# A hybrid encoder layer on one core: query projections from split operands, and where the joined rows are made

## The chip, the cores and the metric

The kernel runs on one core of a Trainium2 chip. The time is the device time of one execution in microseconds (us). PE is the matrix engine (TensorE), DVE the vector engine (VectorE), ACT the scalar engine (ScalarE), POOL is GpSimd and SP the engine that issues most transfers (SyncE). Each engine works through its own list of instructions in the order in which the program gives them, and waits on semaphores where the program says so.

## The reference

One layer on 1024 tokens of width 1024, all in float32. The combined projection gives all head groups their inputs; the change touches the queries of the attention group (`c_q`, 512 columns).

```
h = RMSNorm(x) * norm1_g
z = h @ W_in          # columns: a_x a_g | b_q b_k | b_v b_g | b_a | c_q | c_k c_v
y_a = RG-LRU(a_x, a_g)                    # gates, scan over time, gelu, norm
y_b = GLA(b_q, b_k, b_v, b_g, b_a)        # decay = cumsum(log_sigmoid(b_a @ wa2 + ba)/16) per chunk of 64
y_c = attention(c_q, c_k, c_v)            # per head RMSNorm, rope, window of two chunks, sinks
x = x + concat(y_a, y_b, y_c) @ W_out
x = x + MoE(RMSNorm(x) * norm2_g)         # 4 groups x 8 experts, top 2 of the best group
```

## The kernel before

The kernel is written by hand with one program per engine; nothing is scheduled by a tool. Tokens are handled in 8 tiles of 128 (t = 0..7), the width in 8 blocks of 128 (k = 0..7). The order around the change is the written order of each engine's program.

**Split operands.** A float32 value is kept as a rounded part (`_hi`, type fp32r) and a rest (`_lo`), and a product is the sum of three matmuls, hi by hi, hi by lo and lo by hi. The normalized rows, transposed, are `hT_hi` and `hT_lo`; the weights of the first projections are split too (`A_hi`/`A_lo`, `QK_hi`/`QK_lo`, `KVA_hi`/`KVA_lo`). A `channel_unit` or `split_unit` is one 128x512 (or 128x272) result in one PSUM bank, 24 matmuls over k. The K, V and decay-input unit of tile t is `split_unit(PROJ_KV + t, ...)`.

**Joined rows.** The query units (`unit_q`) and the V/gate units of GLA (`unit_vg`) are `token_unit`s: plain float32 matmuls of the joined rows `hT` = `hT_hi` + `hT_lo` with the weight times the norm's gain. `hT_join(t)` on DVE makes tile t of `hT` in place and signals `hT_whole`. `hT_lo` lies in the buffer `late`, and so do the results `zQ` (queries and keys) and `zVG`; that is why the results can only be written after the joins of the tiles that they cover.

**Banks.** All projection units alternate between two banks: `bank_free(u)` makes PE wait until ACT has copied out unit u-2 (`proj_out`).

**The stage in question** has three chains. PE computes K/V units 0 to 7, query unit 0, eight small transposes, query unit 1, the decay's matmul with `wa2`, query units 2 and 3, the LRU's sums of squares (matmuls with one column, line 1782), and query units 4 and 5. DVE finishes the LRU (two halves of line 1217, a scan, line 1220), then the decay chain (bias, log-sigmoid with ACT, 16 scans, differences, line 1226 to 1265), the norm and rotation of query tiles 0 and 1 (`qk_reduce`, `qk_scale`, `qk_rope`), and the four products of GLA's q and k with the exponentials (line 1280). ACT copies units out (`evac`), squares, and computes the exponentials; `qk_square(1)` waits for `qk_rope(0)` since both use one buffer. `t1(0)`, `t1_evac(0)` and `scores(0)` begin the main loop over tiles s = 0..7, in which query units 6 and 7 are computed in the passes s = 0 and 1 (`Q_AHEAD` is 6). After the loop come the output projection, the router and 32 experts.

In pass s, PE's later part ends with `o_ps`; from it run ACT's square, POOL's root, DVE's `o_ready`, DVE's maxima of the next scores, ACT's exponentials and DVE's `p_ready`, for which PE waits in the next pass.

Of the kernel before, what the change touches and what calls it, by code (L numbers as in the profile page):

```python
# [81 lines left out]
def build(nc, a, out):  # L82
    with ExitStack() as ctx:
# [90 lines left out]
        zVG = late[:, 0:NT * 512].rearrange("p (t c) -> p t c", t=NT)  # L174
        zQ = late[:, NT * 512:NT * 512 + NT * QK].rearrange("p (t c) -> p t c", t=NT)
# [206 lines left out]
        W_QK, W_KVA, W_Q, W_VG = KD + 1, KD + 2, KD + 3, KD + 4  # L382
# [350 lines left out]
        def _(act):  # L733
# [120 lines left out]
            act.wait_ge(hT_whole, NT)  # L854
            nc.scalar.copy(zQ[:, :, SWA_W:QK], zK)
            for t in range(2):
                evac_q(t)
# [11 lines left out]
            act.wait_ge(gla_na, 1)
            link(nc.scalar.activation(GB[:, 1, :], GB[:, 1, :], ACT.Exp))  # L870
            nc.scalar.activation(GB[:, 1, :], GB[:, 1, :], ACT.Ln, bias=1.0).then_inc(gla_ln, 1)
            for t in range(2, 4):
                evac_q(t)
# [13 lines left out]
            for t in range(4, Q_AHEAD):  # L887
                evac_q(t)
# [18 lines left out]
            for s in range(NT):  # L907
# [171 lines left out]
        def _(dve):  # L1079
# [30 lines left out]
            def hT_join(t):  # L1110
                dve.wait_ge(proj_ps, PROJ_KV + t + 1)
                c = slice(t * P, (t + 1) * P)
                V.tensor_tensor(hT[:, :, c], hT_hi[:, :].bitcast(F32).rearrange("p (k t) -> p k t", k=KD)[:, :, c],
                                hT_lo[:, t * D:(t + 1) * D].bitcast(F32).rearrange("p (k t) -> p k t", k=KD),
                                ALU.add).then_inc(hT_whole, 1)

# [1018 lines left out]
```

## Time and profile before

| | before |
|---|---|
| median of 3 runs | 1073.77 us (1073.01 to 1076.82) |
| the profiled execution | 1073.14 us |
| its span (first to last instruction) | 1071.4 us |
| PE busy | 985.5 us, 92% |
| DVE busy | 842.5 us, 79% |
| ACT busy | 660.0 us, 62% |
| POOL busy | 317.5 us, 30% |
| mean granted PE clock | 0.967 |

The profile's page divides the span into 40 slices of 26.8 us and gives each engine's busy tenths, and names the longest groups of instructions. The stage of the change lies between 110 and 235 us. A matmul's end is modelled and lies past the start of the next one, so its cost in a row of matmuls is read from the distance of two starts, not from its duration.

### The profile page before, as it was taken

What the parts mean: (1) busy time and instruction counts of PE and PEld (TensorE: products, weight loads), DVE (VectorE), ACT (ScalarE), POOL (GpSimd) and SP (SyncE); (2) the same over time, 40 slices, a digit from 0 to 9 for tenths busy, and PEclk for the clock granted to TensorE, in tenths of its full rate; (3) what the DMA queues carried; (4) which work ended last, traced back from release to release, by engine and by line L of the source; (5) the groups of instructions that cost most, each with busy time, mean ns of one, the idle gap of its engine ahead of it and who ended that gap; (6) DMA issues with size and microseconds to landing.
All of it is one profiled execution on the core that took longest, in us unless ns stands there. A gap on an engine that the chain in (4) does not pass through costs nothing.

```text
span 1071.4 us, 14121 instructions
## 1 busy us (share of the span) xinstructions
PE 985.5 (92%) x4840; PEld 774.0 (72%) x4840; DVE 842.5 (79%) x1015; ACT 660.0 (62%) x825; POOL 317.5 (30%) x258
## 2 busy tenths in 40 slices
PE   5999999999979999589999999999999999999930
PEld 4887754566557888478888888888888888888820
DVE  5663975589876665679899989898998899999936
ACT  6437345235452333367878787878797878787810
POOL 3000022233311222312434343544362535352000
PEclk9999999999999999789999999999999999999985
DMA  8500320000014000589999999999999999999938
GB/s 275 135 1 1 137 99 1 1 1 2 1 39 158 40 27 34 204 306 369 380 376 389 383 391 394 388 373 399 389 382 386 383 378 382 395 388 388 355 133 356
DMA packets 62708, 257.57 MB, mean 240 GB/s; under 512 B 20488, under 2 KB 22552, under 8 KB 38096
## 3 DMA queue, kind: packets, MB, share of 16 engines
q1 hardware_dynamic: 51120, 235.88, 57.5%
q0 software_dynamic: 9360, 17.03, 4.2%
q10 hardware_dynamic: 2192, 4.20, 1.0%
q8 instruction: 21, 0.34, 0.1%
q14 instruction: 15, 0.12, 0.0%
HBM read 248.98 MB, written 25.17 MB: 256 GB/s over the span
## 4 chain that ended last, share of the span: by engine, by line
PE 62%; DMA 4%; DVE 1%; ACT 1%; issue 0%; SPq 0%; POOLq 0%; DVEq 0%
PE bank L2005 32%; PE bank L2015 16%; PE bank L1968 7%; PE bank L1995 3%; DMA ring<-assignment_rows 3%; PE bank L1917 1%; PE bank L2027 1%; DMA ring<-in_moe_w_gate_dram 1%; PE bank L1906 1%; DMA hT<-xn_scratch,idx 1%; DMA assignment_rows<-zA,asg 0%; DVE late L1670 0%; DVE w_lo L1477 0%; SPq L553 0%; ACT w_hi L998 0%
## 5 line engine op out<-in xcount | busy, mean ns | idle before, releaser
L1477 DVE TENSOR_TENSOR w_lo<-ring,w_hi 128x2048 fp32r<-128x2048 f32 x192 | 436.4, 2287 | 51.7 <-ACT w_hi L998 51.1
L998 ACT CAST w_hi<-ring 128x2048 fp32r<-128x2048 f32 x192 | 368.1, 1917 | 114.6 <-DMA ring<-in_moe_w_up_dram 56.5
L2005 PE MATMUL bank<-w_hi,x_hi 128*128 128x512 f32 x512 | 204.1, 399 | 5.0 <-DVE w_lo L1477 3.6
L2005 PE MATMUL bank<-w_hi,x_lo 128*128 128x512 f32 x512 | 201.0, 393 | 0.0
L2005 PE MATMUL bank<-w_lo,x_hi 128*128 128x512 f32 x512 | 200.1, 391 | 0.0
L1731 PE MATMUL bank<-ring,hT 128*128 128x512 f32 x256 | 114.9, 603 | 0.0
L2005 PEld LDWEIGHTS bank<-w_hi,x_hi 128*128 128x128 f32 x512 | 96.9, 189 | 24.8 <-issue 4.0
L2005 PEld LDWEIGHTS bank<-w_hi,x_lo 128*128 128x128 f32 x512 | 96.7, 189 | 21.0
L2005 PEld LDWEIGHTS bank<-w_lo,x_hi 128*128 128x128 f32 x512 | 97.1, 190 | 19.4
L693 POOL COPY asgc<-asg 128x1 int32 x28 | 36.0, 1285 | 236.5 <-ACT zA L1023 236.5
L1731 PEld LDWEIGHTS bank<-ring,hT 128*128 128x128 f32 x256 | 48.1, 192 | 57.4 <-issue 56.4
L2015 PE MATMUL bank<-w_hi,h_hi 128*128 128x512 f32 x256 | 78.9, 389 | 1.7 <-DVE h_lo L1612 1.7
L2015 PE MATMUL bank<-w_hi,h_lo 128*128 128x512 f32 x256 | 78.8, 389 | 0.0
L2015 PE MATMUL bank<-w_lo,h_hi 128*128 128x512 f32 x256 | 78.8, 389 | 0.0
L674 POOL DMA_INDIRECT hT<-xn_scratch,idxc x28 | 68.2, 2436 | 23.8 <-POOL idxc L679 23.8
L688 POOL DMA_INDIRECT assignment_rows<-zA,asgc x28 | 57.9, 2068 | 24.8 <-POOL asgc L693 23.9
L2015 PEld LDWEIGHTS bank<-w_hi,h_hi 128*128 128x128 f32 x256 | 48.0, 188 | 11.8 <-DVE h_lo L1612 1.9
L1968 PE MATMUL bank<-o_hi,y_hi 128*128 128x512 f32 x128 | 53.5, 418 | 3.1 <-DVE y_lo L1314 3.1
L2015 PEld LDWEIGHTS bank<-w_lo,h_hi 128*128 128x128 f32 x256 | 48.1, 188 | 10.0
L2015 PEld LDWEIGHTS bank<-w_hi,h_lo 128*128 128x128 f32 x256 | 48.1, 188 | 10.0
L679 POOL COPY idxc<-idx 128x1 int32 x28 | 49.1, 1755 | 13.2 <-PE bank L1995 13.2
L1968 PE MATMUL bank<-o_hi,y_lo 128*128 128x512 f32 x128 | 50.9, 398 | 0.0
(324 smaller groups left out, 1628.8 us busy)
## 6 DMA issues: line engine op xcount, KB each, us to landing
ring<-in_moe_w_gate_dram SPq DMA_DIRECT2D x64, 1024.0 KB, 7.8
ring<-in_moe_w_up_dram SPq DMA_DIRECT2D x64, 1024.0 KB, 8.4
ring<-in_moe_w_down_dram SPq DMA_DIRECT2D x64, 1024.0 KB, 8.3
late<-in_x_dram SPq DMA_DIRECT2D x16, 512.0 KB, 7.6
ring<-assignment_rows SPq DMA_DIRECT2D x16, 512.0 KB, 5.8
ring<-in_w_in_dram SPq DMA_DIRECT2D x4, 1024.0 KB, 10.7
ring<-in_w_in_dram SPq DMA_DIRECT2D x2, 2048.0 KB, 9.7
ring<-in_w_out_dram SPq DMA_DIRECT2D x2, 2048.0 KB, 11.1
```

Of the source, the lines that this page charges most:

```text
L674: nc.gpsimd.indirect_dma_start(out=xg[b], out_offset=None, in_=xn_d, in_offset=bass.IndirectOffsetOnAxis(ap=at, axis=0), bounds_check=T - ...
L679: nc.gpsimd.tensor_copy(idxc[:, b, :], idx[:, bass.ds(col, 1)]).then_inc(e_col, 1)
L688: nc.gpsimd.indirect_dma_start(out=y_d, out_offset=bass.IndirectOffsetOnAxis(ap=at, axis=0), in_=yo[b], in_offset=None, bounds_check=TOPK ...
L693: nc.gpsimd.tensor_copy(asgc[:, b, :], asg[:, bass.ds(col, 1)]).then_inc(e_col, 1)
L998: nc.scalar.copy(w_hi[m][:, :], raw[m]).then_inc(e_hi, 1)
L1477: V.tensor_tensor(w_lo[m][:, :], raw[m], w_hi[m][:, :].bitcast(F32), ALU.subtract).then_inc(e_lo, 1)
L1731: last = M(bank[u % 2][:, 0:w.shape[2]], hT[:, k, t * P:(t + 1) * P], w[:, k, :], start=(k == 0), stop=(k == KD - 1))
L1906: last = nc.tensor.transpose(bank[to][:, k * P:(k + 1) * P], x2[:, t, c:c + P], ident[:, :])
L1968: last = M(bank[3 * h + part][:, :], y[t % 2][:, k * P:(k + 1) * P], w[h][:, k * BANK:(k + 1) * BANK], start=(k == ks[0] and n == 0), stop ...
L1995: last = nc.tensor.transpose(bank[2 + h][:, k * P:(k + 1) * P], xg[b][:, (4 * h + k) * P:(4 * h + k + 1) * P], ident[:, :])
L2005: last = M(bank[bk][:, :], l[b][:, xk], w[j][:, wk], start=(kk == 0 and n == 0), stop=(kk == KD - 1 and n == 2))
L2015: last = M(bank[5 + h][:, :], l[:, kk * P:(kk + 1) * P], w[m][:, k * D + h * BANK:k * D + (h + 1) * BANK], start=(kk == 0 and n == 0), sto ...
```

## The change

The query units are computed from the split operands, as the K/V units are: `q_unit(t)` is a `split_unit` with `Q_hi` and `Q_lo`. ACT makes `Q_hi` (in ring slot 1) in two rounds of four between the copies of the K/V units; DVE makes `Q_lo` (in place of the weight in ring slot 3) ahead of the LRU's last steps. The eight joins are no longer made in one row: each stands alone, further back in DVE's program, behind the step named in the diff, and waits for its tile's query unit, which now reads `hT_hi` that the join overwrites. `evac_q(t)` waits for `hT_join(t)`, and copies the tile's keys itself (128x128) in place of one copy of all keys (128x1024). On PE query unit 1 moves behind the decay's matmul. ACT's steps of the decay chain (`Exp`, `Ln`) move ahead of the LRU's squares, and the weighting of `wVG` moves behind the exponentials. The load of the second half of `w_out` into ring slot 1 waits for the last query unit. `zQ` and `zVG` change places in `late`.

```diff
@@ SP
             sp_.dma_start(wO[0].rearrange("p (k n) -> p k n", k=KD), rows(w_out, 0, 512)).then_inc(w_in_full[0], 16)
-            sp_.dma_start(wO[1].rearrange("p (k n) -> p k n", k=KD), rows(w_out, 512, 512)).then_inc(w_in_full[1], 16)
             sp_.wait_ge(lru_y, 2)
             sp_.dma_start(wVG, rows(w_in, C_BV, 512)).then_inc(w_in_full[5], 16)
+            sp_.wait_ge(proj_ps, unit_q(NT - 1) + 1)
+            sp_.dma_start(wO[1].rearrange("p (k n) -> p k n", k=KD), rows(w_out, 512, 512)).then_inc(w_in_full[1], 16)
@@ ACT
             def evac_q(t):
                 u = unit_q(t)
+                act.wait_ge(hT_whole, t + 1)
+                nc.scalar.copy(zQ[:, t, SWA_W:QK], zK[:, t, :])
                 evac(u, ...)
-                if hf == 0:
-                    act.wait_ge(w_in_full[4], 16)
-                    gained(ring[:, 3, :], ring[:, 3, :], 512)
-            for t in range(2, 6):
+            def Q_round(k0):
+                for k in range(k0, k0 + 4):
+                    c = slice(k * SWA_W, (k + 1) * SWA_W)
+                    nc.scalar.mul(Q_hi[:, c], ring[:, 3, c], g1[:, k:k + 1]).then_inc(w_by_act, 1)
+            for t in range(2, 4):
                 evac_kv(t)
+            act.wait_ge(w_in_full[4], 16)
+            Q_round(0)
+            evac_kv(4)
+            Q_round(4)
+            evac_kv(5)
@@ ACT, in the main loop
-                if s + Q_AHEAD < NT:
-                    evac_q(s + Q_AHEAD)
...
                 nc.scalar.activation(ysq[:, :, :], bank[2][:, :].rearrange("p (n k) -> p n k", n=4),
                                      ACT.Square).then_inc(yc_sq, 1)
+                if s + Q_AHEAD < NT:
+                    evac_q(s + Q_AHEAD)
@@ DVE
-            for t in range(NT):
-                hT_join(t)
+            for k in range(KD):
+                c = slice(k * SWA_W, (k + 1) * SWA_W)
+                dve.wait_ge(w_by_act, W_KVA + k + 1)
+                V.scalar_tensor_tensor(Q_lo[:, c], ring[:, 3, c], g1[:, k:k + 1], Q_hi[:, c].bitcast(F32), ALU.mult,
+                                       ALU.subtract).then_inc(w_by_dve, 1)
+            def hT_join(t):
+                dve.wait_ge(proj_ps, unit_q(t) + 1)
...
+                if j == 0:
+                    hT_join(0)          # between the halves of the LRU
+            hT_join(1)                  # behind gla_na
             qk_reduce(0)
+            hT_join(2)
             qk_scale(0)
...
+            hT_join(3)                  # behind gla_b
             qk_rope(0)
             qk_reduce(1)
...
+            hT_join(4)
             qk_scale(1)
...
             qk_rope(1)
+            hT_join(5)
...
+                if s + Q_AHEAD < NT:    # main loop, behind o_ready
+                    hT_join(s + Q_AHEAD)
@@ PE
+            def q_unit(t):
+                split_unit(unit_q(t), (Q_hi, Q_lo), SWA_W, t, first=W_KVA if t == 0 else None)
...
-            pe.wait_ge(w_by_act, W_Q)
-            token_unit(unit_q(0), wQ, 0).then_inc(proj_ps, 1)
+            q_unit(0)
```

What stands in the engines' lists at the two places that matter most:

On DVE, from the LRU's last steps (`zA`, `uc`) to the scale of query tile 0. Before, the joins are the row with x8:

```order
L1113 TENSOR_TENSOR hT<-hT_hi,hT_lo 128x8x128 x8
L1217 TENSOR_TENSOR zA<-zA,ring 128x1024
L1218 SCALAR_TENSOR_TENSOR uc<-ring,zA 128x1024
L1220 TENSOR_TENSOR zA<-uc,zA 128x1024
L1217 TENSOR_TENSOR zA<-zA,ring 128x1024
L1218 SCALAR_TENSOR_TENSOR uc<-ring,zA 128x1024
L1220 TENSOR_TENSOR zA<-uc,zA 128x1024
L1226 TENSOR_SCALAR ring<-bank,ba 128x512 x2
L1227 SCALAR_TENSOR_TENSOR ring<-ring 128x1024
L1231 TENSOR_REDUCE qst<-sqs 128x10
L1237 TENSOR_TENSOR late<-late,qst 128x640
```

Now, up to the third join:

```order
L1223 SCALAR_TENSOR_TENSOR Q_lo<-ring,g,Q_hi 128x512 x8
L1234 TENSOR_TENSOR zA<-zA,ring 128x1024
L1235 SCALAR_TENSOR_TENSOR uc<-ring,zA 128x1024
L1237 TENSOR_TENSOR zA<-uc,zA 128x1024
L1228 TENSOR_TENSOR hT<-hT_hi,hT_lo 128x8x128
L1234 TENSOR_TENSOR zA<-zA,ring 128x1024
L1235 SCALAR_TENSOR_TENSOR uc<-ring,zA 128x1024
L1237 TENSOR_TENSOR zA<-uc,zA 128x1024
L1245 TENSOR_SCALAR ring<-bank,ba 128x512 x2
L1246 SCALAR_TENSOR_TENSOR ring<-ring 128x1024
L1228 TENSOR_TENSOR hT<-hT_hi,hT_lo 128x8x128
L1251 TENSOR_REDUCE qst<-sqs 128x10
```

The eight joins in a row have given way to the eight rests of the weight, and single joins stand among the steps of the LRU and of the decay.

On ACT, from the squares of query tile 0 (`sqs`) to the decay's exponentials (the four 128x1024 activations behind the third table load). Before:

```order
L862 ACTIVATE sqs<-late 128x640
L868 ACTIVATE zA<-zA 128x1024 x2
L870 ACT_TABLE_LOAD
L870 ACTIVATE ring<-ring 128x1024
L871 ACT_TABLE_LOAD
L871 ACTIVATE ring<-ring 128x1024
L781 COPY late<-bank 128x2x4x64 x2
L862 ACTIVATE sqs<-late 128x640
L766 ACTIVATE ring<-ring,g 128x512 x8
L879 ACT_TABLE_LOAD
L879 ACTIVATE ring<-ring 128x1024
```

Now:

```order
L877 ACTIVATE ring<-ring 128x1024
L790 COPY late<-kT 128x128
L784 COPY late<-bank 128x2x4x64
L881 ACTIVATE zA<-zA 128x1024 x2
L790 COPY late<-kT 128x128
L784 COPY late<-bank 128x2x4x64
L872 ACTIVATE sqs<-late 128x640
L886 ACT_TABLE_LOAD
L886 ACTIVATE ring<-ring 128x1024
```

Two copies of query units (2 and 3) stood ahead of the second square before; now units 1 and 2 do, and the copy of unit 3 stands behind all exponentials. The eight weightings of `wVG` (line 766) are gone from ahead of them.

## Rows read from the trace of the kernel before

**Rows 1.** PE, in order of time: start us, us, line, count
```profile
122.66 7.03 PE L1731 MATMUL bank<-ring,hT 128*128 128x512 f32 x16
130.40 7.03 PE L1731 MATMUL bank<-ring,hT 128*128 128x512 f32 x16
137.37 1.98 PE L1775 MATMUL bank<-ring,wa 16*128 16x512 f32 x4
...
153.11 3.63 PE L1782 MATMUL bank<-ones,zA 128*128 128x1 f32 x32
156.60 15.68 PE L1731 MATMUL bank<-ring,hT 128*128 128x512 f32 x32
...
174.04 0.66 PE L1817 MATMUL bank<-kT,uc 64*128 64x64 f32 x8 [1.10 <-ACT kdt L899]
```

**Rows 2.** ACT while PE computes split units of 128x512 (idle, releaser)
```profile
79.59 0.59 ACT L781 COPY zG<-bank 128x512 f32<-128x512 f32 x1 [4.85 <-PE bank L1710]
80.08 5.02 ACT L766 ACTIVATE ring<-ring,g 128x512 f32<-128x512 f32 x8
```

**Rows 3.** DVE before 100 us, groups by form: count, busy us, mean ns
```profile
L1132 DVE SCALAR_TENSOR_TENSOR A_lo<-ring,g,A_hi 128x512 fp32r<-128x512 f32 x8 | 5.4, 745 | 0.0
```

**Rows 4.** DVE, in order of time, the stage of the change
```profile
118.68 9.17 DVE L1113 TENSOR_TENSOR hT<-hT_hi,hT_lo 128x1024 f32<-128x1024 f32 x8
127.76 1.22 DVE L1217 TENSOR_TENSOR zA<-zA,ring 128x1024 f32<-128x1024 f32 x1
...
136.06 1.22 DVE L1220 TENSOR_TENSOR zA<-uc,zA 128x1024 f32<-128x1024 f32 x1
138.53 0.75 DVE L1226 TENSOR_SCALAR ring<-bank,ba 128x512 f32<-128x512 f32 x1 [1.24 <-PE bank L1775]
...
140.24 1.23 DVE L1227 SCALAR_TENSOR_TENSOR ring<-ring 128x1024 f32<-128x1024 f32 x1
...
144.66 0.82 DVE L1237 TENSOR_TENSOR late<-late,qst 128x640 f32<-128x640 f32 x1 [2.46 <-POOL qst L606]
145.40 1.22 DVE L1256 SCALAR_TENSOR_TENSOR ring<-ring 128x1024 f32<-128x1024 f32 x1
...
153.39 0.69 DVE L1265 TENSOR_SCALAR ring<-ring 128x1024 f32<-128x1024 f32 x1
...
162.97 0.82 DVE L1237 TENSOR_TENSOR late<-late,qst 128x640 f32<-128x640 f32 x1 [3.21 <-POOL qst L606]
164.81 5.18 DVE L1280 SCALAR_TENSOR_TENSOR ring<-ring,zG 128x1024 f32<-128x1024 f32 x4 [1.02 <-ACT ring L879]
...
172.65 0.27 DVE L1284 MEMSET zG<- 128x256 f32 x1
```

**Rows 5.** ACT, in order of time, the same stage
```profile
113.78 0.27 ACT L792 COPY kT<-bank 128x128 f32<-128x128 f32 x1 [2.52 <-PE bank L1722]
...
144.26 1.06 ACT L871 ACTIVATE ring<-ring 128x1024 f32<-128x1024 f32 x1
...
156.78 0.74 ACT L862 ACTIVATE sqs<-late 128x640 f32<-128x640 f32 x1 [2.88 <-DVE late L1251]
...
162.43 1.28 ACT L879 ACT_TABLE_LOAD   x1
...
167.93 0.57 ACT L781 COPY late<-bank 128x512 f32<-128x512 f32 x1
172.32 0.59 ACT L781 COPY late<-bank 128x512 f32<-128x512 f32 x1 [3.82 <-PE bank L1731]
```

**Rows 6.** DVE in the main loop, first maxima of pass 1
```profile
199.79 0.68 DVE L1329 TENSOR_REDUCE sst<-bank 128x4 f32<-128x512 f32 x1
```

**Rows 7.** PE in the main loop, end of pass 0 and pass 1
```profile
193.12 0.71 PE L1881 MATMUL bank<-zG,ring 128*64 128x256 f32 x4
...
206.33 1.09 PE L1858 MATMUL bank<-ident,zA 128*128 128x128 f32 x8 [0.35 <-DVE zA L1347]
```

**Rows 8.** One stretch: us, PE busy (x), granted PE clock, DMA share, GB/s
```profile
158.00:159.00 1.00, 1.00 (x2) 0.50 0.00 0
```

More of the change, by code:

```diff
@@ L173, in build @@
         x2 = xs
-        zVG = late[:, 0:NT * 512].rearrange("p (t c) -> p t c", t=NT)
-        zQ = late[:, NT * 512:NT * 512 + NT * QK].rearrange("p (t c) -> p t c", t=NT)
+        zQ = late[:, 0:NT * QK].rearrange("p (t c) -> p t c", t=NT)
+        zVG = late[:, NT * QK:NT * QK + NT * 512].rearrange("p (t c) -> p t c", t=NT)
         ri = ring[:, 4, :].rearrange("p (n t) -> p n t", n=4)
@@ L226, in build @@
         KVA_lo = over("KVA_lo", ring_at + 2 * SLOT_B, KD * (256 + GLA_R))
+        Q_hi = over("Q_hi", ring_at + SLOT_B, KD * SWA_W)
+        Q_lo = over("Q_lo", ring_at + 3 * SLOT_B, KD * SWA_W)
         o_hi = [over(f"o_hi{h}", ring_at + (3 + h) * SLOT_B, KD * BANK) for h in range(2)]
@@ L381, in build @@
         PROJ_ALL = 36
-        W_QK, W_KVA, W_Q, W_VG = KD + 1, KD + 2, KD + 3, KD + 4
+        W_QK, W_KVA, W_Q, W_VG = KD + 1, KD + 2, 2 * KD + 2, 2 * KD + 3
         ROWS_X = 2 * NT
@@ L853, in _ @@
                                bank[4 + hf][0:GLA_R, :]).then_inc(aT_out, 1)
[L854 to L857, printed above, removed]
+            evac_q(0)
             def qk_square(t):
+                act.wait_ge(proj_out, unit_q(t) + 1)
                 if t >= 1:
@@ L862, in qk_square @@
                 nc.scalar.activation(sqs[:, :], zQ[:, t, :], ACT.Square).then_inc(qk_sq, 1)
-            act.wait_ge(proj_out, PROJ_Q + 1)
             qk_square(0)
+            act.wait_ge(gla_na, 1)
+            link(nc.scalar.activation(GB[:, 1, :], GB[:, 1, :], ACT.Exp))
+            nc.scalar.activation(GB[:, 1, :], GB[:, 1, :], ACT.Ln, bias=1.0).then_inc(gla_ln, 1)
+            evac_q(1)
             for j in range(2):
@@ L868, in _ @@
                 nc.scalar.activation(zA[:, j, :], zA[:, 2 + j, :], ACT.Square).then_inc(lru_ysq, 1)
[L869 to L873, printed above, removed]
+            evac_q(2)
             qk_square(1)
-            act.wait_ge(w_in_full[5], 32)
-            gained(ring[:, 4, :], ring[:, 4, :], 512)
             act.wait_ge(gla_b, 1)
@@ L885, in _ @@
             nc.scalar.activation(GB[:, 1, :], GB[:, 1, :], ACT.Exp, scale=1.0 / GLA_TAU).then_inc(gla_exp, 1)
-            for t in range(4, Q_AHEAD):
-                evac_q(t)
+            evac_q(3)
+            act.wait_ge(w_in_full[5], 32)
+            for k in range(KD):
+                c = slice(k * 512, (k + 1) * 512)
+                last = nc.scalar.mul(ring[:, 4, c], ring[:, 4, c], g1[:, k:k + 1])
+                if k == 3:
+                    evac_q(4)
+            last.then_inc(w_by_act, 1)
+            evac_q(5)
             def t1_evac(t):
@@ L1108, in hT_rest @@
                                 hT_tile(hT_hi[:, :].bitcast(F32), t, h), ALU.subtract).then_inc(rows_lo, 1)
[L1110 to L1115, printed above, removed]
             for t in range(4):
@@ L1212, in _ @@
                                        ALU.mult).then_inc(lru_m2, 1)
-            for t in range(NT):
-                hT_join(t)
+            for k in range(KD):
+                c = slice(k * SWA_W, (k + 1) * SWA_W)
[4 more added lines that the diff above has]
+                dve.wait_ge(proj_ps, unit_q(t) + 1)
+                c = slice(t * P, (t + 1) * P)
+                V.tensor_tensor(hT[:, :, c], hT_hi[:, :].bitcast(F32).rearrange("p (k t) -> p k t", k=KD)[:, :, c],
+                                hT_lo[:, t * D:(t + 1) * D].bitcast(F32).rearrange("p (k t) -> p k t", k=KD),
+                                ALU.add).then_inc(hT_whole, 1)
             for j in range(2):
@@ L1712, in channel_unit, with split_unit @@
                 last.then_inc(proj_ps, 1)
-            def split_unit(u, w, n, t):
+            def q_unit(t):
+                split_unit(unit_q(t), (Q_hi, Q_lo), SWA_W, t, first=W_KVA if t == 0 else None)
+            def split_unit(u, w, n, t, first=None):
                 bank_free(u)
                 for k in range(KD):
+                    if first is not None:
+                        pe.wait_ge(w_by_dve, first + k + 1)
                     x_hi_ = hT_hi[:, k * T + t * P:k * T + (t + 1) * P]
@@ L1771, in _ @@
                     last.then_inc(aT_ps, 1)
-            token_unit(unit_q(1), wQ, 1).then_inc(proj_ps, 1)
             for hf in range(2):
@@ L1776, in _ @@
                   start=True, stop=True).then_inc(alpha_ps, 1)
-            for t in range(2, 4):
-                token_unit(unit_q(t), wQ, t).then_inc(proj_ps, 1)
+            for t in range(1, 4):
+                q_unit(t)
             pe.wait_ge(lru_ysq, 2)
@@ L1785, in _ @@
             for t in range(4, Q_AHEAD):
-                token_unit(unit_q(t), wQ, t).then_inc(proj_ps, 1)
+                q_unit(t)
             def t1(t):
@@ L1861, in _ @@
                 if s + Q_AHEAD < NT:
-                    token_unit(unit_q(s + Q_AHEAD), wQ, s + Q_AHEAD).then_inc(proj_ps, 1)
+                    q_unit(s + Q_AHEAD)
                 pe.wait_ge(proj_out, unit_vg(s) + 1)
@@ L1955, in _ @@
                     if t == 0:
-                        pe.wait_ge(w_by_dve, W_KVA + 4 * h + 4)
+                        pe.wait_ge(w_by_dve, W_Q + 4 * h + 4)
                     if t >= 1:
```

## The prediction

> **What bounds the kernel now.** I read the order of time on PE first, since PE carries most of the work. From the last K/V unit to the end of query unit 5, PE has no pause at all: unit 0 starts at 122.66, the last two units run from 156.60 for 15.68 us, and the first pause is the 1.10 us before the first scores at 174.04, spent on ACT's copies of `t1_evac(0)` [rows 1]. So here PE sets the time, and the reader is to see that a cheaper query unit would shorten this stretch one for one if nothing else stood close behind. The second reading is how close. DVE ends the second rotation at 172.65 [rows 4], only half a microsecond after PE's unit 5, and is itself a chain. ACT's square of tile 1 starts at 156.78 when DVE's rotation of tile 0 releases it, and the exponentials, a table load first, run from 162.43 to the copy at 167.93 [rows 5]. Two chains with almost no slack lie under the one that is cut. Third, the main loop: in pass 1 PE waits 0.35 us for DVE's probabilities [rows 7], and DVE begins the maxima for them at 199.79 without any idle time ahead, straight behind `o_ready` [rows 6]. That chain starts from PE's last matmuls of pass 0 (193.12, 0.71 long, [rows 7]), so in the loop too, two things bound together.
>
> **The price of a unit.** A plain unit is the distance of starts, 137.37 - 130.40 = 6.97 us [rows 1]. A split unit of 128x512 is read from ACT, which copies one out and waits for the next: 4.85 idle and 0.59 of copy give 5.44 us [rows 2]. The new unit has the same 24 matmuls of 512 columns, only rows and weights change roles; I take 5.45. Gain per unit 1.52, eight units 12.2 us of PE work.
>
> **The new preparations.** `Q_hi` is eight ACT operations, 5.02 us in all [rows 2], in two rounds of 2.5. Each stands where ACT idled 2.52 us waiting for a K/V unit [rows 5], so I cost them at nothing; without that cover they would delay the copies of K/V units by up to 2.5 each, and PE has two banks in between. `Q_lo` is the form of `A_lo`: 5.4 us for eight [rows 3]. It stands where the joins took 9.17 [rows 4]: from 118.7 to 124.1. PE needs its first part at 122.66 and each next one 0.68 later, which DVE just delivers. Gain for DVE here 3.7 us, to be given back by eight single joins of 1.2 each (9.17/8 = 1.15 in a row, a little more alone). The load of `w_out`'s second half is needed after the loop; moved behind unit 7 it has some 100 us: nothing.
>
> **The new order, step by step** (times on the clock of the trace before).
> PE: unit 0 from 122.66 to 128.1. Transposes 0.8 (130.40 - 122.66 is 7.74, of which the unit is 6.9), 128.9. The decay's matmul stood behind unit 1, which covered ACT's copy of the transposes; that cover is gone. I estimate 0.4 of wait (nothing to 1). The matmul takes 1.98 [rows 1]: 131.3. Units 1 and 2: 136.75 and 142.2.
> DVE: first LRU half from 124.1; two halves take 127.76 to 137.28, so 4.8 each [rows 4]: 128.9. Join 0: 130.1. Second half: 134.8. Bias and minimum, 2.8 without their waits (138.53 to 141.47 [rows 4]): 137.6, which is 3.9 earlier than before. This is the part moved forward. Join 1: 138.8, reduction of tile 0, 0.7 (141.47 to 144.66 less the idle 2.46): 139.5. POOL answers 2.46 later [rows 4]. But **join 2 stands here and waits for unit 2, until 142.2**. It ends at 143.4, the scale at 144.2. ACT's `Ln` is ready 3.85 after the minimum (141.47 to 145.32 [rows 4, 5]), so at 141.5, and not last. The decay chain, 145.40 to 154.08 [rows 4], is 8.7: 152.9. Join 3: 154.1. Rotation of tile 0, 2.7: 156.8. Before, that point was 156.74. The 3.9 have been spent: 2.4 on joins 2 and 3, the rest on the wait for unit 2 and join 1.
> ACT: copies unit 1 at 141.5 (0.59 and a key copy of 0.27 [rows 5]), so unit 3 starts on time at 142.2 and ends at 147.65. LRU sums 3.5 [rows 1]: 151.15. Unit 4: 156.6, or 158.3 at the lower clock (below). But ACT stands at the square of tile 1 until 156.8, as before, and unit 3 is copied behind the exponentials: square 0.7, then the 5.5 us of 162.43 to 167.93 [rows 5], to 163.0, copy to 163.9. **PE is idle from about 158 to 163.9**, for want of a bank. Unit 5: 169.4, or 171.3 with a low clock.
> DVE: join 4 fits into the 3.21 that it waits for POOL [rows 4]. Scale of tile 1 ends at 163.8, now without the 1.02 wait for ACT: products 5.1 (168.9), rotation 2.74 (171.65), join 5 (172.85). ACT then copies unit 5 (173.7), and `t1_evac(0)` takes until the scores as before, 172.91 to 174.04 = 1.1 [rows 1, 5]: scores at 174.8, **0.8 later than before**. The six units ahead of the loop, 9.1 us cheaper, move its start not at all forward.
> Main loop: pass 0 gains 1.52 of unit 6, and join 6 puts 1.2 between `o_ready` and the maxima, which DVE begins at once today [rows 6]; the same in pass 1. `evac_q` needs the join, but stands behind ACT's last work of the pass. Net 0.3 each.
> Sum: +0.8 - 2x1.52 + 2x1.2 = **+0.2 us**. The profiled run took 1073.14, so 1073.3; its three runs' median lies 0.6 above it. I say 1073.5.
>
> **The clock.** Behind the LRU's sums, 32 matmuls of one column in 3.63 us, two plain units took 15.68 instead of 13.94 [rows 1], and the granted clock was 0.50, the lower of 2.4 and 1.2 GHz [rows 8]: 1.7 us lost. A pause of 5.9 us should do the same to unit 5, which has 2.2 us of slack to join 5, so it costs nothing in the sum.
> The Trainium skill ("TensorE: Matmul & The Clock Gate", on HAM oscillation) says that the gate closes the clock after pauses of PE and that each burst then starts cold. By it the change is worse than the sum of its matmuls; the trace's rows around the one-column matmuls agree.
>
> **The rivals.**
> 1. *The clock falls again at the start of the loop.* Between unit 5 (171.3) and the scores (174.8) PE has only the small transposes. Before, the pause was 1.10 and the clock stayed. If it falls, the first VG unit loses 1.7 on the path: 1075.2. For: PE does little there, and the one-column matmuls ahead of unit 4 did lower it [rows 1, 8]. Against: no row shows it behind a pause of this kind, and the one before, 1.10, was a third as long. By the Trainium skill's rule (same page and section) this is the likelier course; its figure would be the same 1075.2. Chance 0.28.
> 2. *Faster: PE remains the bound.* If the waits on DVE and ACT are shorter than I string them, all eight units count: 1073.1 - 12.2 = 1060.9. For: PE never paused before. Against: unit 3 cannot leave its bank before the exponentials, and DVE's chain from 142 to 172 has 2 us of waits in it at most. From half of it (6 us) it would be seen. Chance 0.08.
> 3. *The joins in the loop are hidden.* Then only the units count there: +0.8 - 3.0 gives 1070.9. Against: maxima directly behind `o_ready` [rows 6]. Chance 0.12.
> 4. *Slower: a clock that stays low.* If it stays at half from the pause at 158 into the loop, unit 5 takes 10.9, to 174.8; join, copies and scores follow, to 178.0, so +4.0, and the first VG unit adds 1.7: 1078.8. It decides once unit 5 ends past 171.65. Chance 0.08.
> Forecast as summed, with a range of its own from 1071.5 to 1074.8: 0.44.
>
> **How the numbers follow.** The measurement can tell about 0.5%, 5.4 us, from no change. Cases 1, 3 and the forecast lie within it; half of the doubt in step lengths (1 or 2 us each way) goes over the edge in no case but 2 and 4. Faster 0.09, same 0.82, slower 0.09. The range, 1068.5 to 1078.0, holds forecast, 1 and 3, and part of 4.
>
> **What the profile after would show.** Query units 5.45 apart; DVE idle about 2.6 us ahead of join 2; the square of tile 1 within a microsecond of 156.8; PE idle 5 to 6 us ahead of unit 5, waiting for an ACT copy; join 5 near 172 and scores 174 to 175.5; in pass 1 a wait for the probabilities of 1 to 1.6 instead of 0.35. If the scores of pass 0 start before 171, or unit 3 leaves its bank before 160, my chain is wrong. If the distance of query units is not near 5.45, the price is.

## The result

| | before | after |
|---|---|---|
| median of 20 runs each | 1075.01 us (1072.76 to 1079.20) | 1080.24 us (1075.90 to 1083.84) |
| ratio, with its 95% interval | | 1.0043 [1.0031, 1.0055] |
| the profiled execution | 1073.14 us | 1081.83 us |
| its span | 1071.4 us | 1080.1 us |
| mean granted PE clock | 0.967 | 0.956 |

The change makes the kernel slower by 0.43%, 4.6 us by the ratio, just inside the 0.5% that I had set as the bound for "no change". Neither kernel is near the predicted 1073.5: the 20 runs of the kernel before have their median 1.2 us above the three-run median that the prediction stood on, and the kernel after lies past the top of the range (1078.0).

PE's busy time in the page of after shows little of what was saved:

```profile
PE 982.3 (91%) x4904; PEld 790.6 (73%) x4904; DVE 848.1 (79%) x1023; ACT 660.3 (61%) x832; POOL 324.0 (30%) x258
```

Eight units that are 1.52 us shorter should take 12.2 us from the 985.5 of before; it fell by 3.2. In the stage alone (A and B below) it fell by 4.9, from 171.0 to 166.1, as some 12 us more of PE's busy time there are at the lower clock, at which matmuls take up to twice as long. Outside the stage it rose by 1.7.

**Where the time went.** I divide the stage into A, from the first of the joins in a row (before, 118.68) or the first `Q_lo` that took their place (after, 117.74) on DVE to the first scores, and B, from there to the transposes of the probabilities in the seventh pass (s = 6), where all query units are long done. Before, A is 55.36 and B 119.83 us, together 175.19. After, they are 57.28 and 121.92, together 179.20: **4.0 us more**, 1.9 in A and 2.1 in B. A second profile of each kernel gives 175.14 and 179.33, so this repeats to 0.2 us. The rest of the 8.7 us between the two profiled spans doesn't repeat. The stage starts 0.9 us earlier after the change, the stretch from B to the start of the last expert matmul is 2.65 longer (735.42 and 738.07), and from there to the end it is 3.0 more (42.1 and 45.1). In the second pair of profiles these two stretches are 1.1 and 3.3 us shorter after the change, and over thirteen profiles they lie between 734.3 and 739.1 and between 42.1 and 47.5 without an order by kernel (the expectation of after_again below counts the last stretch from 0.7 us earlier).

PE after, in order of time (to compare with [rows 1, 7]; start, us, engine, line, tiles, count, idle time before and its releaser; the split matmuls of a query unit follow one another, here the first of units 3 and 5):

```profile
127.18 1.03 PE L1798 MATMUL bank<-ident,zAV 128*16 128x128 f32 x8
128.44 1.98 PE L1804 MATMUL bank<-ring,wa 16*128 16x512 f32 x4 [0.23 <-ACT ring L864]
...
135.93 0.39 PE L1753 MATMUL bank<-Q_hi,hT_hi 128*128 128x512 f32 x1
...
141.37 0.39 PE L1753 MATMUL bank<-Q_hi,hT_hi 128*128 128x512 f32 x1
...
146.81 4.16 PE L1811 MATMUL bank<-ones,zA 128*128 128x1 f32 x32
...
163.12 0.61 PE L1753 MATMUL bank<-Q_hi,hT_hi 128*128 128x512 f32 x1 [3.90 <-ACT late L784]
...
170.30 0.60 PE L1828 MATMUL bank<-ident,late 128*128 128x128 f32 x4
...
175.02 1.12 PE L1846 MATMUL bank<-kT,uc 64*128 64x64 f32 x8 [3.90 <-ACT kdt L913]
175.90 1.20 PE L1843 MATMUL bank<-kT,uc 64*128 64x128 f32 x8
177.03 8.81 PE L1762 MATMUL bank<-ring,hT 128*128 128x512 f32 x16
...
207.55 0.65 PE L1828 MATMUL bank<-ident,late 128*128 128x128 f32 x4 [0.96 <-DVE late L1271]
...
209.64 1.09 PE L1887 MATMUL bank<-ident,zA 128*128 128x128 f32 x8 [0.35 <-DVE zA L1371]
```

The reader is to see the distance of two units, 141.37 - 135.93 = 5.44, as priced, and then that the saved time turns into two waits of 3.90 us, one for ACT ahead of unit 5 and one ahead of the scores. Behind the second, the scores (175.02 to 177.03, 2.01) and the first VG unit (177.03 to the next row at 185.67, 8.64) are slow.

The granted clock around them (us, busy share and count of PE, PEld, DVE, ACT and POOL, PE clock, DMA share, GB/s), to compare with [rows 8]:

```profile
155.00:156.00 1.00, 1.00 (x4) 0.81 (x3) 0.91 (x3) 0.00 (x0) 0.00 (x0) 0.50 0.00 0
164.00:165.00 1.00, 1.00 (x4) 0.81 (x3) 1.00 (x2) 1.00 (x3) 1.00 (x1) 0.50 0.00 0
174.00:175.00 1.00, 0.00 (x0) 0.01 (x1) 0.06 (x1) 0.87 (x4) 0.00 (x0) 0.50 0.00 0
179.00:180.00 1.00, 1.00 (x3) 0.48 (x2) 0.04 (x1) 1.00 (x8) 0.00 (x0) 0.50 0.00 0
181.00:182.00 1.00, 1.00 (x4) 0.52 (x3) 0.34 (x2) 0.59 (x5) 0.00 (x0) 1.00 0.00 0
```

PE stands still from 171.1 to 175.0, the clock falls to the lower level at 173.6, and returns at 180.4. The fall behind the one-column matmuls is there as before (155), now 6.8 us long instead of 3.4, and there is a third one of 3.4 us at the end of the wait ahead of unit 5 (164).

DVE after (to compare with [rows 4, 6]), and the same engine's line for the four products:

```profile
117.74 5.38 DVE L1223 SCALAR_TENSOR_TENSOR Q_lo<-ring,g,Q_hi 128x512 fp32r<-128x512 f32 x8
...
135.18 1.23 DVE L1246 SCALAR_TENSOR_TENSOR ring<-ring 128x1024 f32<-128x1024 f32 x1
...
141.57 1.23 DVE L1228 TENSOR_TENSOR hT<-hT_hi,hT_lo 128x1024 f32<-128x1024 f32 x1 [3.30 <-PE bank L1753]
142.71 0.82 DVE L1257 TENSOR_TENSOR late<-late,qst 128x640 f32<-128x640 f32 x1
...
162.62 0.83 DVE L1257 TENSOR_TENSOR late<-late,qst 128x640 f32<-128x640 f32 x1 [2.14 <-POOL qst L609]
163.37 6.08 DVE L1303 SCALAR_TENSOR_TENSOR ring<-ring,zG 128x1024 f32<-128x1024 f32 x4
...
172.02 1.22 DVE L1228 TENSOR_TENSOR hT<-hT_hi,hT_lo 128x1024 f32<-128x1024 f32 x1
```

```profile
L1303 DVE SCALAR_TENSOR_TENSOR ring<-ring,zG x4: 1218/1392/2308, 163.4 to 168.1; 128x1024 f32<-128x1024 f32 x4
```

Join 2 waits 3.30 for unit 2; join 5 comes at 172.02. The four products take 6.08 us where they took 5.18 [rows 4]; one of them lasts 2308 ns against a least of 1218 (the columns are least, median and most). Beside it the gain of tile 1 on POOL, after and then before:

```profile
163.53 2.20 POOL L613 TENSOR_TENSOR late<-late,qg 128x512 f32<-128x512 f32 x1 [0.94 <-DVE late L1257]
```

```profile
163.87 1.27 POOL L610 TENSOR_TENSOR late<-late,qg 128x512 f32<-128x512 f32 x1 [0.94 <-DVE late L1237]
```

Before, DVE's wait of 1.02 us for ACT [rows 4] let most of POOL's operation pass (it ends 0.3 us into DVE's first product); after, that wait is gone, POOL begins 0.16 us into DVE's first product, lasts 2.20 instead of 1.27, and DVE's second product stretches to 2.31. The Trainium skill ("SBUF — State Buffer", SBUF: two separate sides) says that an operation of DVE with two SBUF inputs and one of GpSimd that reads SBUF take a shared port in turns, each holding it for its whole instruction. This trace agrees: POOL's extra 0.93 is about what was left of the first product (1.0), and DVE's second ends (166.8) about one product's length behind POOL's end (165.7).

ACT after (to compare with [rows 5]):

```profile
156.04 0.74 ACT L872 ACTIVATE sqs<-late 128x640 f32<-128x640 f32 x1 [12.43 <-DVE late L1271]
156.79 1.28 ACT L886 ACT_TABLE_LOAD   x1
...
162.49 0.58 ACT L784 COPY late<-bank 128x512 f32<-128x512 f32 x1
...
173.27 0.30 ACT L790 COPY late<-kT 128x128 f32<-128x128 f32 x1 [4.60 <-DVE hT L1228]
```

The copy that frees unit 3's bank comes at 162.49, behind all exponentials; and ACT waits 4.60 us for join 5 before it may copy unit 5, on which the scores hang.

### The profile page after: what moved, and what is told of

It reads as the page before. It is cut to its first block, busy times and chain, and to the rows that moved or that the text cites. A ratio compares the mean times of both kernels' runs of the same rounds, so it can differ in the third digit from the quotient of the medians.

```text
span 1080.1 us, 14264 instructions
## 1 busy us (share of the span) xinstructions
PE 982.3 (91%) x4904; PEld 790.6 (73%) x4904; DVE 848.1 (79%) x1023; ACT 660.3 (61%) x832; POOL 324.0 (30%) x258
## 3 DMA queue, kind: packets, MB, share of 16 engines
q1 hardware_dynamic: 51120, 235.88, 57.3%
## 4 chain that ended last, share of the span: by engine, by line
PE 61%; DMA 4%; DVE 1%; ACT 1%; issue 0%; SPq 0%; POOLq 0%; DVEq 0%
PE bank L2034 32%; PE bank L2044 16%; PE bank L1997 7%; DMA ring<-assignment_rows 3%; PE bank L2024 3%; PE bank L1946 1%; PE bank L2056 1%; DMA ring<-in_moe_w_gate_dram 1%; PE bank L1935 1%; DMA hT<-xn_scratch,idx 1%; DMA assignment_rows<-zA,asg 0%; DVE late L1696 0%; DVE w_lo L1503 0%; SPq L556 0%; ACT w_hi L1012 0%
## 5 line engine op out<-in xcount | busy, mean ns | idle before, releaser
L691 POOL DMA_INDIRECT assignment_rows<-zA,asgc x28 | 64.2, 2295 | 24.8 <-POOL asgc L696 23.0
L1762 PE MATMUL bank<-ring,hT 128*128 128x512 f32 x128 | 58.7, 613 | 0.0
L1997 PE MATMUL bank<-o_lo,y_hi 128*128 128x512 f32 x128 | 51.2, 400 | 0.0
```

The source lines that it names most:

```text
L691: nc.gpsimd.indirect_dma_start(out=y_d, out_offset=bass.IndirectOffsetOnAxis(ap=at, axis=0), in_=yo[b], in_offset=None, bounds_check=TOPK ...
L1762: last = M(bank[u % 2][:, 0:w.shape[2]], hT[:, k, t * P:(t + 1) * P], w[:, k, :], start=(k == 0), stop=(k == KD - 1))
L1997: last = M(bank[3 * h + part][:, :], y[t % 2][:, k * P:(k + 1) * P], w[h][:, k * BANK:(k + 1) * BANK], start=(k == ks[0] and n == 0), stop ...
```

## The experiments

The theory after the result: PE's saved time is lost to two chains, DVE with joins and rotation ahead of `t1_evac(0)`, and ACT's exponentials; and the pause that this leaves on PE ahead of the scores lowers the clock at the start of the loop. Its main rival was that the clock falls there for another reason (the split matmuls themselves, or something that stays from 155), and that the loop is longer through the joins alone. The expectations use A and B as above; "pass 7" in them is the seventh pass. Each ratio is against runs of the kernel before on the same chip, whose medians lie between 1074.96 and 1075.58 us.

| kernel | A | B | PE's wait ahead of the scores | median, us | ratio to before |
|---|---|---|---|---|---|
| before | 55.36 | 119.83 | 1.10 | 1075.01 | 1 |
| before_again | 55.37 | 119.77 | 1.10 | 1074.59 | 0.9982 [0.9962, 1.0003] |
| after | 57.28 | 121.92 | 3.90 | 1080.24 | 1.0043 [1.0031, 1.0055] |
| after_again | 57.27 | 122.06 | as after | 1078.43 | 1.0021 [1.0001, 1.0041] |
| e1_fill | 58.21 | 119.33 | filled | 1077.82 | 1.0021 [1.0003, 1.0039] |
| e2_swap | 54.47 | 119.36 | 1.10 | 1076.19 | 1.0003 [0.9981, 1.0024] |
| e3_joins_late | 58.61 | 121.00 | 3.18 | 1078.63 | 1.0034 [1.0017, 1.0051] |
| e4_join2 | 56.07 | 122.01 | 3.51 | 1077.12 | 1.0018 [0.9998, 1.0038] |
| e6_three_small | 53.67 | 118.03 | 1.10 | 1071.99 | 0.9954 [0.9931, 0.9976] |
| e5_reordered | 48.68 | 117.91 | 1.10 | 1069.24 | 0.9930 [0.9905, 0.9955] |
| e5_again | 48.70 | 118.84 | 1.10 | 1068.04 | 0.9932 [0.9914, 0.9950] |
| e7_sums_spread | 45.60 | 122.32 | 1.10 | 1068.61 | 0.9938 [0.9918, 0.9959] |
| e8_before_sums | 58.36 | 121.71 | 1.10 (3.83 ahead of the transposes) | 1081.70 | 1.0063 [1.0039, 1.0088] |

A and B are from one profile each. They repeat to 0.2 us for before and after, and to 0.9 for e5; the medians carry the scatter of all later stages.

**e1_fill: the pause filled with matmuls.** PE computes 16 more products whose result nobody uses, between the transposes and the scores.

```diff
+            for k in range(16):
+                M(bank[7][:, :], hT_hi[...], Q_hi[...])
             pe.wait_ge(w_by_act, W_VG)
```

> The changed kernel, with 16 extra split matmuls of 128x512 (3.6 us of PE work, their result unused) between the transposes of tile 0 and the first scores, where PE now waits 3.9 us for ACT and its clock falls to half. Two stretches are compared: A, from the first part of Q_lo on DVE to the first scores, 57.3 us in the changed kernel; B, from the first scores to the transposes of the probabilities of pass 7, 121.9 us (119.8 in the kernel before). Theory, the clock costs 2.6 us there (1 in the scores, 1.7 in the first VG unit): A stays 57.3, B falls to 119.3, the granted clock is 1.00 through the first VG unit, the whole 2.6 us faster than the changed kernel. Rival, the loop is late only because its start is late: B stays at 121.9 with matmuls of full speed in the first VG unit making no difference later, since DVE's chain takes over.

PE of e1_fill, from unit 5, and the clock of one us each in unit 4, in the wait ahead of unit 5 and in the first VG unit:

```profile
162.99 0.79 PE L1753 MATMUL bank<-Q_hi,hT_hi 128*128 128x512 f32 x1 [7.07 <-ACT late L784]
...
175.83 0.66 PE L1846 MATMUL bank<-kT,uc 64*128 64x64 f32 x8
...
176.92 7.13 PE L1762 MATMUL bank<-ring,hT 128*128 128x512 f32 x16
```

```profile
151.00:152.00 1.00, 1.00 (x6) 0.82 (x5) 0.97 (x3) 0.00 (x0) 0.00 (x0) 1.00 0.00 0
159.00:160.00 1.00, 0.00 (x0) 0.00 (x0) 1.00 (x1) 0.97 (x2) 0.91 (x2) 0.50 0.00 0
178.00:179.00 1.00, 1.00 (x4) 0.45 (x3) 0.87 (x6) 0.30 (x2) 0.00 (x0) 1.00 0.00 0
```

No wait ahead of the scores, full clock, scores in 1.09 and the VG unit in 6.97 (176.92 to 183.89). B falls by 2.6 us, and this although every other instruction of the loop is that of after. The rival that the split matmuls lower the clock falls here: 16 more of them keep it up.

A grows by 0.9, against the expectation. In this profile the clock did not fall behind the one-column matmuls, so unit 4 ended early; PE then waited 7.07 us for ACT, and the clock fell in that wait instead, at 158.9, and stayed low for 10.2 us. Counted from the stage's start, unit 5 ended 1.3 us later than in after, and the added matmuls with it. So the fall behind the one-column matmuls, which all other profiles with these in a row have, is not certain.

**e2_swap: the copy of unit 5 behind `t1_evac(0)`.**

```diff
-            evac_q(5)
             t1_evac(0)
+            evac_q(5)
```

> The changed kernel with ACT's t1_evac(0) ahead of its copy of query unit 5, which waits for join 5. Theory, the wait for join 5 is what holds the first scores and with it opens the pause in which the clock falls: A 57.3 to 54.6 (the scores then follow the transposes at once), the pause shrinks from 3.9 to some 1.2, the clock stays up and B is 119.3; 5.3 us faster than the changed kernel in all, about 1075. Rival, DVE has to be done anyway (join 5, then the expansion of q) before the scores are of use: B grows by what A loses.

```profile
173.14 0.66 PE L1846 MATMUL bank<-kT,uc 64*128 64x64 f32 x8 [1.10 <-ACT kdt L912]
...
174.23 7.13 PE L1762 MATMUL bank<-ring,hT 128*128 128x512 f32 x16
```

```profile
176.00:177.00 1.00, 1.00 (x4) 0.47 (x3) 0.74 (x6) 0.43 (x3) 0.00 (x0) 1.00 0.00 0
```

These are PE and the clock of e2_swap. The scores no longer hang on join 5; the wait is the 1.10 of before, the clock stays up, A falls by 2.8 and B by 2.6. So the join in front of `t1_evac(0)` is what makes the pause, and the pause is what lowers the clock: two different ways of removing it (e1, e2) give B 119.33 and 119.36. Against before's 119.83 that leaves -0.5 for units and joins of the loop, where I had -0.6.

**e3_joins_late: joins 6 and 7 a pass later.** They leave their place behind `o_ready` for one behind the squares' reduction.

```diff
-                if s + Q_AHEAD < NT:
-                    hT_join(s + Q_AHEAD)      # behind o_ready
...
+                if 1 <= s <= NT - Q_AHEAD:
+                    hT_join(s - 1 + Q_AHEAD)  # behind qk_reduce(s + 2)
```

> The changed kernel with joins 6 and 7 moved from behind o_ready to DVE's place ahead of the state's products of the next pass; the copies of query units 6 and 7 wait for join 4 only, which is all that the cells under them need, and the copies of VG units wait for joins 5 to 7. In pass 1 DVE idles 5.6 us at that place, in pass 2 hardly. Theory, each join between o_ready and the maxima costs its 1.15 on the chain that sets the pass: B 121.9 to 120.7, since join 6 becomes free and join 7 still costs. Rival, PE bounds the passes 0 and 1 and the joins are hidden: B unchanged at 121.9.

From the transposes of one pass to those of the next, passes 0 to 1 take 21.32 us instead of 22.45 and passes 1 to 2 21.37 instead of 22.52: a join costs 1.13 and 1.15 where the change put it. But pass 0 is 0.47 longer to its transposes (12.17 to 12.64): in this profile 6.4 us of the low clock lie behind the start of the scores, in that of after 5.4. And the pass that takes join 7 grows by 0.94 (15.91 to 16.85), so B gains 0.9 only. A grew by 1.3, which I had not expected, through another fall of the clock, shown here in PE's unit 1, and join 1 waits 1.36 for that unit:

```profile
132.00:133.00 1.00, 1.00 (x4) 0.73 (x3) 0.97 (x2) 0.00 (x0) 0.00 (x0) 0.50 0.00 0
```

It comes right behind the eight transposes, a wait of 0.23 and the decay's matmul with 16 rows, and of the ten profiles whose programs are the same up to there two have it (this one and e5_again). What decides is left open.

**e4_join2: join 2 behind the decay chain.**

```diff
-            hT_join(2)
             qk_scale(0)
             ...  # the decay chain to gla_b
+            hT_join(2)
             hT_join(3)
```

> The changed kernel with join 2 moved from ahead of qk_scale(0), where DVE waits 3.3 us for query unit 2, to behind the decay chain. Theory, that wait stands on the chain to the scores: decay chain, rotation, square, exponentials and products all come about 2.3 us earlier (3.3 of wait less what POOL and ACT still need), the first scores too: A 57.3 to 55.0, total 2.3 us faster. Rival, PE's units set the start of the loop: A unchanged, the time is lost later in a longer wait for unit 5.

DVE of e4_join2:

```profile
140.53 0.82 DVE L1257 TENSOR_TENSOR late<-late,qst 128x640 f32<-128x640 f32 x1 [2.46 <-POOL qst L609]
...
149.92 2.35 DVE L1228 TENSOR_TENSOR hT<-hT_hi,hT_lo 128x1024 f32<-128x1024 f32 x2
```

Measured from the first `Q_lo`, the scale starts 2.0 us earlier (140.53 - 117.54 against 142.71 - 117.74), but behind the chain both joins stand in a row, 2.35 for two: a join moved past a chain is still paid when the chain's successor stands behind it. My estimate left out the join's own 1.15. What is gained there is the idle time, 3.30 less POOL's 2.46; A fell by 1.2, and the other 0.4 comes from POOL. Its first operation for the norm of tile 1, after and then in e4:

```profile
159.95 0.60 POOL L608 TENSOR_SCALAR qst<-qst 128x10 f32<-128x10 f32 x1
```

```profile
158.94 0.21 POOL L608 TENSOR_SCALAR qst<-qst 128x10 f32<-128x10 f32 x1
```

In after it stands beside join 4 on DVE (159.26 to 160.49) and ends right behind it. In e4 it has passed before join 4 starts, at 159.41. The wait ahead of the scores stayed at 3.51, and there the clock fell.

**e6_three_small: e2, e3 and e4 together.** No new edit.

> The changed kernel with the three small edits together: t1_evac(0) ahead of the copy of unit 5, join 2 behind the decay chain, joins 6 and 7 late. Theory, the costs are separate: A 57.3 less 2.8 and 1.2 = 53.3, B 119.4 less 0.9 = 118.5; about 1073.5, 6 to 7 us faster than the changed kernel. Rival, they hide one another and the sum is no better than the largest (1076).

The single effects on after, less the fall of the clock in e3, add up to A 57.28 - 2.81 - 1.21 = 53.3 and B 121.92 - 2.56 - 0.92 = 118.4. Measured are 53.67 and 118.03; B is a little lower than the sum, as e3's own B carries 0.47 of the clock. It is faster than before by 0.46% (0.24 to 0.69%).

**e5_reordered: DVE and ACT in the order in which PE needs them.** The exponentials of ACT stand ahead of the copy of unit 3 and the second square; on DVE the four products follow the rotation of tile 0 and join 3, and tile 1's norm, join 5 and rotation come after what the first scores need. It also holds the moves of e3 and e4 (joins 6 and 7 late, join 2 behind the decay chain), and takes from the copy of unit 5 its wait for join 5. The lines below show only what is new.

```diff
 # DVE
-            qk_reduce(1); lrug; hT_join(4); qk_scale(1)
             products with the exponentials (4)
+            qk_reduce(1); lrug
             St, expand_q(0)
+            hT_join(4); qk_scale(1); qk_rope(1)
-            qk_rope(1); hT_join(5)      # join 5 now in pass 0
 # ACT
-            qk_square(1)
             exponentials
+            evac_q(3); qk_square(1)
```

> The changed kernel with its waits and orders taken off the two chains. A copy of query unit t waits only for the joins of the cells that its result overwrites (0, 1, 1, 2, 3, 3, 4, 4); join 2 behind the decay chain, join 5 in pass 0 behind the first maxima, joins 6 and 7 as in the run of late joins; ACT's exponentials ahead of the square of tile 1, and its copy of unit 3 right behind them; DVE's four products ahead of the norm of tile 1, which POOL needs only later. Theory, PE's unit 5 then ends near 163 instead of 171 and nothing of DVE or ACT is left behind it: A 57.3 to about 47, B 121.9 to 118.2 to 119.9, 12 to 14 us faster than the changed kernel (1066 to 1068) and 7 to 9 faster than the kernel before. The four products take 5.0 instead of 6.1 us, since POOL does not work at that time. Rival, three products save nothing because PE was never the bound of this stretch: about 1075 as the kernel before.

Its DVE, then its PE:

```profile
155.04 4.63 DVE L1298 SCALAR_TENSOR_TENSOR ring<-ring,zG 128x1024 f32<-128x1024 f32 x4
```

```profile
166.33 0.66 PE L1847 MATMUL bank<-kT,uc 64*128 64x64 f32 x8 [1.10 <-ACT kdt L913]
...
167.43 7.13 PE L1763 MATMUL bank<-ring,hT 128*128 128x512 f32 x16
```

The products start 8.3 us earlier than after, and take 4.63 us: POOL works on nothing larger than 128x8 beside them. Against before, A is 6.7 us shorter and B 1.9, 8.6 of the 12.2 us that the eight units save. The kernel is 0.70% faster than before (0.45 to 0.95%), and 11.0 us under after by the medians, 12.6 by the stage. **e5_again**, the same kernel, confirms it:

> The reordered kernel once more beside the two, for a comparison on one chip: A 48.7, B 117.9, 1069.

1068.04 us, 0.9932 [0.9914, 0.9950]. Its A is the same 48.70, its B 0.9 longer.

**after_again and before_again: both kernels unchanged, once more.**

> The changed kernel once more, for its scatter: A 57.3 (58.6 if the clock falls at the decay's matmul, as in one run), B 121.9 if the clock falls at the first scores again, 119.3 if not; 1080 in all. The stretch from the last expert's last matmul to the end, 45.8 in the first profile against 42.8 in the kernel before, should scatter by some us without regard to the change.

> The kernel before once more, with a profile, for its scatter: A 55.4, B 119.8, and from the last expert's matmul to the end anything from 42 to 48 us; 1075 in all.

They gave the 175.14 and 179.33 above. In after_again the clock is low from 175.5 to 182.3 in its own time, where its pause is too, so the fall repeats. The two ratios, 1.0021 and 0.9982, differ by 0.0039, close to the 0.0043 of the result.

**e7_sums_spread: e5 with the LRU's one-column sums two by two between the blocks of query unit 4.**

```diff
-            for t in range(NT): lru_sums(t)
-            for t in range(4, Q_AHEAD): q_unit(t)
+            lru_sums(NT - 1)
+            split_unit(unit_q(4), (Q_hi, Q_lo), SWA_W, 4, between=lru_sums)
+            q_unit(5)
```

> The reordered kernel with the LRU's 16 one-column products no longer in a row of 3.6 us but two at a time behind each block of query unit 4 (the pair of tile 7 ahead of it). In the reordered kernel's profile the clock was low for 6.8 us from 149 on, behind those products, and units 4 and 5 are on the path there: 3.4 us. Theory, the row of one-column products is what lowers the clock: it stays up between 145 and 165, A 48.7 to about 46, since DVE's and ACT's last steps stand some 3 us behind PE; 1066 to 1067. Rival, the clock falls anyway, for PE does as many narrow products: A 48.7, no change.

```profile
163.23 0.66 PE L1853 MATMUL bank<-kT,uc 64*128 64x64 f32 x8 [1.10 <-ACT kdt L913]
175.54 1.28 PE L1894 MATMUL bank<-ident,zA 128*128 128x128 f32 x8 [2.57 <-DVE zA L1372]
```

PE of e7. Between 145 and 165 the clock stayed at its upper level: spread among wide matmuls the sums don't lower it here, and A falls by 3.1 us. But in pass 0 PE then waits 2.57 us for the probabilities, since DVE's rotation of tile 1, which itself waits for POOL, stands ahead of the maxima. Join 5 is hidden, as DVE waits for ACT's exponentials behind it:

```profile
166.59 0.49 DVE L1266 TENSOR_TENSOR sqs<-late,sin 128x320 f32<-128x320 f32 x1 [1.91 <-POOL late L614]
...
171.16 1.16 DVE L1229 TENSOR_TENSOR hT<-hT_hi,hT_lo 128x1024 f32<-128x1024 f32 x1
173.82 0.17 DVE L1370 TENSOR_TENSOR sst<-sst 128x8 f32<-128x8 f32 x1 [1.50 <-ACT sst L932]
```

The clock falls there, from 176.3 to 179.7, and B is back at 122.3. Over all, nothing is gained over e5.

**e8_before_sums: the same spreading in the kernel before.**

> The kernel before with the same edit in its plain query unit 4. Its clock fell for 3.4 us there, 1.7 us on PE's path. Theory: clock up, query unit 5 ends 1.7 us earlier, but DVE's second rotation ended only 0.5 us after it before, so A falls by no more than about 0.5 (the scores wait for t1 after both, and t1 does not need the second rotation: then by 1.7). 1073.5 to 1074.7. Rival: no change of the clock, 1075.

DVE of e8, and its PE:

```profile
162.36 0.17 DVE L1271 TENSOR_SCALAR ra<-bank 128x8 f32<-128x8 f32 x1 [4.42 <-PE bank L1785]
...
167.79 6.04 DVE L1280 SCALAR_TENSOR_TENSOR ring<-ring,zG 128x1024 f32<-128x1024 f32 x4
```

```profile
173.99 1.09 PE L1805 MATMUL bank<-ident,late 128*128 128x128 f32 x4 [3.83 <-DVE ring L1280]
...
176.61 1.12 PE L1823 MATMUL bank<-kT,uc 64*128 64x64 f32 x8 [1.10 <-ACT kdt L899]
```

I missed this one by 7 us and by the sign. The clock did stay up at the sums, but the last sum now comes with the end of the unit. `ra`, which waits for it, stood at the head of everything that DVE does for tile 1, and DVE waited 4.42 us: norm, products and transposes came late, PE waited 3.83, and the clock was low from 173.9 to 180.7 instead. The four products, with no wait for ACT ahead of them, took 6.04 us here too, in the kernel before. It shows from the other side how little slack the two chains have in the kernel before, and that a pause with a fall of the clock behind it isn't peculiar to the changed kernel.

## Why the prediction was wrong

**What held.** PE bound the stage before, and a unit costs 5.44 us (5.45 given). `Q_hi` and `Q_lo` are hidden, the latter in 5.38. Join 2 waits 3.30 for unit 2 (2.6 given). The profile of after starts the stage 0.94 us earlier than that of before (117.74 and 118.68), as single profiles of one kernel do too, so the other times are counted from there: the square of tile 1 at 38.3 (38.1 given), join 5 at 54.3 (53.0), the scores at 57.3 (56.1). That 172.02 and 175.02 lie in the forecast's "near 172" and "174 to 175.5" is luck. The joins of the loop aren't hidden: 1.13 and 1.15 each, against which rival 3 falls. In pass 1 they appear as 0.96 us ahead of the transposes of line 1828 and 0.35 ahead of the probabilities, 1.3 in all, where I had given 1 to 1.6 ahead of the probabilities alone. Rival 2 falls with PE's two waits of 3.90. Where the clock doesn't fall, the loop gives -0.5 (-0.6 given).

**The step that failed most: the clock at the start of the loop.** It was rival 1, given 0.28 and priced at 1.7 us. The clock fell in each of the four profiles with a wait of 3.2 to 3.9 us ahead of the scores (after, after_again, e3, e4), and in none of those where it was 1.10 or filled (e1, e2, e6, both of e5, e7). So what I gave a bit over one chance in four, and left out of the sum, came every time, and it costs 2.6: I counted the VG unit (8.64 less 6.97 is 1.67) and not the scores ahead of it, which run at the lower clock too (2.01 less 1.09 is 0.92). My argument against it, that no row shows a fall behind such a pause, was no argument: the kernel before has no such pause. The Trainium skill's rule that I quoted ("TensorE: Matmul & The Clock Gate", HAM oscillation) pointed the right way, and these traces agree with it for this pause; it should have moved the chance. The rows that I called in agreement with it beforehand were no such case: PE is shown busy all through the one-column matmuls.

**The second: the four products.** I took 5.1 from [rows 4] and cancelled the 1.02 of wait ahead of them. But the wait was what kept DVE mostly out of POOL's way. From the first product to the rotation behind the last it took 5.10 before and takes 6.00 after, and that is 0.90 of the 1.1 us by which A exceeds my +0.8; the rest is small differences along DVE's chain. e8, the kernel before with that wait gone, has the products in 6.04 as well, and e5, where POOL has only a small operation beside them, in 4.63. This shows the collision and not the operation to be the cause, and also that the 5.18 of before held some 0.5 of it already.

**The base.** 1073.14 and the three-run median 1073.77 are at the fast end of 20 runs with a median of 1075.01: 1.2 us.

**One size on the way.** PE's wait ahead of unit 5 was 3.90 and not 5.6: unit 4 started at 150.8, but ran at the lower clock behind the sums for most of its length and ended at 159.2. It cost nothing, as I had said, since join 5 came later anyway.

The sum with these sizes: my +0.2, +1.1 (A), +2.6 (clock) and 0.1 (loop) is 4.0, and 4.0 and 4.2 were measured over the stage. The ratio gives 4.6, between 3.3 and 5.9 by its interval. The difference of the medians of after and before, 5.2, leaves up to 1.2 us that no experiment here assigns to anything.

**What I did not see.** I treated the DVE and ACT chains as given and asked only what the change gains behind them. e5 shows that the gain of the cheaper units was real and merely stood behind work that the first scores don't need. The kernel before was not run in that order; as PE had no pause in A there but the 1.10 [rows 1], the order alone could have given it little more than that. e2, one moved line, takes back 5.4 us of the stage (179.20 to 173.83), and its ratio to the kernel before is 1.0003 (0.9981 to 1.0024).

## What to carry to other kernels

When an engine that sets the pace becomes faster, list what the next stage's first instruction truly needs, and move everything else (a copy-out, a join, the next tile's rotation) behind it; else the gain turns into a wait in front of it. Price a new pause on PE as the pause plus everything that runs at the lower clock behind it, small matmuls included, and give the fall a high chance when the pause is clearly longer than those behind which the clock stayed up. And a wait that an edit removes may have kept two engines apart: look at what the neighbour does in the interval that opens.

## What the runs showed of the hardware

- A PE wait of 3.2 to 3.9 us, following small transposes, brought the clock to 0.50 for 6.8 us in four profiles of four; waits of 1.10 us after the same transposes did in none of seven. Waits elsewhere came with a fall too: 2.57 in e7, 3.83 in e8, and 2.4 to 7.1 ahead of unit 5 in the seven profiles that have one.
- The LRU's sums in a row (16 products of one column, 32 in the profile) were followed by a low clock, although PE is shown busy, in ten profiles of eleven, for 3.4 to 6.8 us; in e1 they were not. Spread two by two among the matmuls of a unit, 24 in e7 and 8 in e8, they did not lower it.
- DVE and POOL working on SBUF at the same moment: 1.22 became 2.31 us for DVE's product, 1.27 became 2.20 for POOL's 128x512 product, and 0.21 became 0.60 for its 128x10 operation beside a join.
- Behind the same instructions in the same order (the transposes and the decay's matmul) the clock fell at 130 to 132 us in two profiles of ten. So one profile of a stage can carry a fall that another lacks.
